# Hybrid decoder layer: second-half buffers placed anew, and part of their loads issued while the last head pair is computed

## The edit

Three things change; the arithmetic stays. (1) The second-half buffers get other SBUF places: x1_0, W_o weights (wog) and wple lie in the V buffer that the last head pair does not use (114 to 150 KB), six of the seven LN vectors in the K planes of head pairs 0 to 2 (82 to 106 KB), cw, cb and halo above all attention buffers. The up-projection ring, gT, pT, the seventh vector (b_ple_gate), gtmp and x1_1 stay over buffers still in use. (2) SyncE issues wog, x of window 0, the six vectors and wple once s_acc has reached 48 (head pairs 0 to 2 done), cw and cb at the program's start, and the ring, b_ple_gate and x of window 1 after s_norm 64. b_ple_gate gets a semaphore of its own, waited for at window 1. (3) W_o of the first two 128-token tiles is issued by PE once all masks are applied (banks 0 to 3), the other two after s_norm 64; the order of banks changes with it. The halo is cleared at the start.

```diff
@@ -180,18 +180,18 @@
 
     t0 = 82 * KB
     lnp = {nm: sb("lnp_" + nm, [128, D], F32, t0 + 4 * KB * i) for i, nm in enumerate(LNP)}
-    x1s = [sb("x1_%d" % i, [128, 4, D], F32, 110 * KB + 16 * KB * i) for i in range(2)]
-    gT = sb("gT", [128, NF, 512], BF16, 142 * KB)
-    pT = sb("pT_sb", [128, 2, 512], BF16, 164 * KB)
-    ring = [sb("ring%d" % i, [128, D], BF16, 166 * KB + 2 * KB * i) for i in range(NR)]
-    wog = [sb("wog%d" % i, [128, D], BF16, 186 * KB + 2 * KB * i) for i in range(8)]
-    wple = [sb("wple%d" % i, [128, D], BF16, 202 * KB + 2 * KB * i) for i in range(2)]
-    abuf = [sb("abuf%d" % i, [128, 520], F32, 206 * KB + 2080 * i) for i in range(2)]
-    cacc = [sb("cacc%d" % i, [128, 512], F32, 211 * KB + 2 * KB * i) for i in range(2)]
-    gtmp = [sb("gtmp%d" % i, [128, D], F32, 215 * KB + 4 * KB * i) for i in range(2)]
-    cw = sb("cw", [128, 3 * NF], F32, 223 * KB)
-    cb = sb("cb", [128, NF], F32, 223 * KB + 288)
-    halo = sb("halo", [128, NF, 2], F32, 223 * KB + 384)
+    gtmp = [sb("gtmp0", [128, D], F32, 110 * KB), sb("gtmp1", [128, D], F32, 219 * KB + 128)]
+    x1s = [sb("x1_0", [128, 4, D], F32, 114 * KB), sb("x1_1", [128, 4, D], F32, 151 * KB)]
+    wog = [sb("wog%d" % i, [128, D], BF16, 130 * KB + 2 * KB * i) for i in range(8)]
+    wple = [sb("wple%d" % i, [128, D], BF16, 146 * KB + 2 * KB * i) for i in range(2)]
+    gT = sb("gT", [128, NF, 512], BF16, 167 * KB)
+    pT = sb("pT_sb", [128, 2, 512], BF16, 189 * KB)
+    ring = [sb("ring%d" % i, [128, D], BF16, 191 * KB + 2 * KB * i) for i in range(NR)]
+    abuf = [sb("abuf%d" % i, [128, 520], F32, 211 * KB + 2080 * i) for i in range(2)]
+    cacc = [sb("cacc%d" % i, [128, 512], F32, 215 * KB + 128 + 2 * KB * i) for i in range(2)]
+    cw = sb("cw", [128, 3 * NF], F32, 223 * KB + 256)
+    cb = sb("cb", [128, NF], F32, 223 * KB + 256 + 288)
+    halo = sb("halo", [128, NF, 2], F32, 223 * KB + 256 + 384)
 
     G = attention_tiles()
     NG = len(G)
@@ -222,7 +222,7 @@
     s_sc, s_exp, s_mk, s_pv = (sem(n) for n in ("scored", "exped", "masked", "pv_done"))
     s_acc, s_rc, s_norm = (sem(n) for n in ("acc_done", "recip_done", "attn_done"))
 
-    s_lnp = sem("lnp_in")
+    s_lnp, s_bpl = sem("lnp_in"), sem("bpl_in")
     s_cw, s_cb, s_halo0 = (sem(n) for n in ("cw_in", "cb_in", "halo_zero"))
     s_ring = [sem("ring_in%d" % i) for i in range(NR)]
     s_wog = [sem("wog_in%d" % i) for i in range(8)]
@@ -508,16 +508,15 @@
                 ins.then_inc(s_wd, 1)
 
         pe.wait_ge(s_idf, 16)
-        pe.wait_ge(s_cg, 32)
+
+        pe.wait_ge(s_mk, 4 * NG)
+        wo(0, 0, 0)
+        wo(0, 1, 2)
         pe.wait_ge(s_norm, 64)
-        wo(0, 0, 4)
-        wo(0, 1, 6)
-        wo(0, 2, 0)
-        wo(0, 3, 2)
-        transposes(0, 0, 0, 4)
-        transposes(0, 1, 0, 6)
-        transposes(0, 2, 0, 0)
-        transposes(0, 3, 0, 2)
+        wo(0, 2, 4)
+        wo(0, 3, 6)
+        for tt in range(4):
+            transposes(0, tt, 0, 2 * tt)
         pe.wait_ge(s_wple[0], 16)
         pe.wait_ge(s_wple[1], 16)
         for w in range(NW):
@@ -676,7 +675,7 @@
         act.wait_ge(s_cb, 16)
         act.wait_ge(s_halo0, 1)
         for tt in range(4):
-            copy_T(0, tt, s_tr1, s_ct1, (4, 6, 0, 2)[tt])
+            copy_T(0, tt, s_tr1, s_ct1, 2 * tt)
         saved = ac.n
         for w in range(NW):
             for f in range(NF):
@@ -709,6 +708,7 @@
 
     def dve_program(dve):
         ch = Tick(nc, "dve_chain")
+        dve.memset(halo[:], 0.0).then_inc(s_halo0, 1)
         dve.wait_ge(s_invf, 16)
         dve.wait_ge(s_pos, 16)
         n = ch.up(dve.tensor_copy(out=rt[0][:], in_=pos_i[:]))
@@ -904,17 +904,17 @@
             dve.scalar_tensor_tensor(out=x1[:, tt, :], in0=x1[:, tt, :], scalar=2.0 * ALPHA, in1=gtmp[tt % 2][:],
                                      op0=ALU.mult, op1=ALU.add).then_inc(s_x3, 1)
 
-        dve.wait_ge(s_cg, 32)
-        dve.memset(halo[:], 0.0).then_inc(s_halo0, 1)
         dve.wait_ge(s_cw, 16)
-        dve.wait_ge(s_lnp, 16 * 7)
+        dve.wait_ge(s_lnp, 16 * 6)
         for tt in range(4):
-            add1(0, tt, (4, 6, 0, 2)[tt])
+            add1(0, tt, 2 * tt)
             meanvar(0, 0, tt, s_x1a)
             if tt:
                 affine(0, 0, tt - 1)
         affine(0, 0, 3)
         for w in range(NW):
+            if w == 1:
+                dve.wait_ge(s_bpl, 16)
             for f in range(NF):
                 n = NF * w + f
                 aj = f % 2
@@ -1083,6 +1083,8 @@
                 sp.dma_start(out=bsb[64 * hf:64 * (hf + 1), gp, :],
                              in_=bs_d[2 * gp + hf, :].partition_broadcast(64)).then_inc(s_lz, 16)
         sp.dma_start(out=identf[:], in_=ident_d).then_inc(s_idf, 16)
+        sp.dma_start(out=cw[:], in_=cw_d).then_inc(s_cw, 16)
+        sp.dma_start(out=cb[:], in_=cb_d).then_inc(s_cb, 16)
 
         for i, src in enumerate((rt[5], rt[6], rt[7])):
             sp.wait_ge(s_sin, i + 1)
@@ -1163,20 +1165,21 @@
                     sp.wait_ge(s_a, NF * uw + uc // 2 + 1)
             sp.dma_start(out=ring[m % NR][:], in_=tape[8 + c]).then_inc(s_ring[m % NR], 16)
 
-        sp.wait_ge(s_norm, 64)
+
+        sp.wait_ge(s_acc, 48)
         for i in range(4):
             sp.wait_ge(s_tape[i], 16 * (NCHUNK // 4))
         load_wo()
         for tt in range(4):
             load_x(0, tt)
-        for nm in LNP:
+        for nm in LNP[:6]:
             sp.dma_start(out=lnp[nm][:], in_=ln_d[nm][0, :].partition_broadcast(128)).then_inc(s_lnp, 16)
-        sp.dma_start(out=cw[:], in_=cw_d).then_inc(s_cw, 16)
-        sp.dma_start(out=cb[:], in_=cb_d).then_inc(s_cb, 16)
+        for k in range(2):
+            sp.dma_start(out=wple[k][:], in_=tape[82 + k]).then_inc(s_wple[k], 16)
+        sp.wait_ge(s_norm, 64)
         for m in range(NR):
             ring_load(m)
-        for k in range(2):
-            sp.dma_start(out=wple[k][:], in_=tape[82 + k]).then_inc(s_wple[k], 16)
+        sp.dma_start(out=lnp[LNP[6]][:], in_=ln_d[LNP[6]][0, :].partition_broadcast(128)).then_inc(s_bpl, 16)
         for tt in range(4):
             load_x(1, tt)
         m = NR
```

## The computation

```python
def reference(x, p, positions, w_in, ..., w_ple_in, ln3_g, ln3_b):   # x (8, 4096, 1024) f32
        h = x @ w_in[i]                       # [q | k | v] 8 heads of 64, [u | z] 8 gMLP groups of 64
        ...
        attn = _dilated_attention(q, k, v)    # (window, dilation) in (128,1), (512,4), (2048,16)
        gm = _chunked_gmlp(u, z, ln_z_g[i], ln_z_b[i], w_s[i], b_s[i])
        mix = jnp.concatenate([attn, gm], axis=-1) @ w_o[i]
        x = _layernorm(ALPHA * x + mix, ln1_g[i], ln1_b[i])
        a = _causal_dwconv(x @ w_ff_a[i], conv_w[i], conv_b[i])          # D_FF = 2816
        ff = (jax.nn.gelu(a, approximate=False) * (x @ w_ff_b[i])) @ w_ff_down[i]
        x = _layernorm(ALPHA * x + ff, ln2_g[i], ln2_b[i])
        gate = jax.nn.sigmoid(x @ w_ple_gate[i] + b_ple_gate[i])
        ple = gate * (p[i] @ w_ple_in[i])
        x = _layernorm(ALPHA * x + ple, ln3_g[i], ln3_b[i])
```

## Where the time went without the edit

| what | value |
|---|---|
| median of 3 runs (lowest to highest) | 2230.24 us (2223.67 to 2451.41) |
| profiled execution: time, span of its slowest core (core 6) | 2225.88 us, 2224.3 us |
| spans of the eight cores | 2188.5 to 2224.3 us |
| PE busy | 1973.1 us (89%) |
| DVE busy | 1264.0 us (57%) |
| ACT busy | 791.6 us (36%) |
| GpSimd busy | 234.9 us (11%) |
| DMA | 269.27 MB, mean 121 GB/s |

### Its profile

One profiled execution on the slowest core, in us unless ns is written; L12 is line 12 of the kernel. 1 busy time (PEld: TensorE's weight loads), 2 busy tenths in 40 slices (PEclk: granted clock), 3 DMA queues, 4 the chain that ended last, 5 costly groups with the idle time before them and its releaser, 6 DMA issues.

```text
span 2224.3 us, 35959 instructions; the slowest of 8 cores (2188.5 to 2224.3 us)
## 1 busy us (share of the span) xinstructions
PE 1973.1 (89%) x11504; PEld 1021.4 (46%) x11504; DVE 1264.0 (57%) x1695; ACT 791.6 (36%) x1447; POOL 234.9 (11%) x386
## 2 busy tenths in 40 slices
PE   3699999999999859989999998998998998998974
PEld 1244444677777624444444444444444444444332
DVE  1635444344444335658738838838838838838736
ACT  1122232666676505314314314314314314314401
POOL 2112122311000010010000000001001001001011
PEclk9899999786887769999999999999999999999987
DMA  9546644785400164444453553652553652653520
GB/s 148 91 66 94 95 79 70 123 139 90 83 2 1 26 218 133 115 151 144 136 180 104 179 178 95 185 184 87 190 183 84 198 179 81 204 166 100 156 67 38
DMA packets 178723, 269.27 MB, mean 121 GB/s; under 512 B 64944, under 2 KB 81584, under 8 KB 176944
## 3 DMA queue, kind: packets, MB, share of 16 engines
q1 hardware_dynamic: 162624, 228.49, 34.6%
q0 software_dynamic: 15920, 38.48, 13.1%
HBM read 284.01 MB, written 43.38 MB: 147 GB/s over the span
## 4 chain that ended last, share of the span: by engine, by line
PE 65%; DVE 15%; issue 9%; DMA 3%; ACT 3%; another core or an unknown queue 2%; SPq 1%; POOL 1%; DVEq 1%; POOLq 0%; ACTq 0%
PE ps L503 13%; PE ps L492 12%; PE ps L391 8%; PE ps L318 7%; PE ps L468 5%; PE ps L431 5%; PE ps L314 4%; DVE x L861 4%; PE ps L450 3%; PE ps L424 3%; DVE lnst L850 3%; DVE cacc L934 2%; PE ps L457 1%; ACT cacc L697 1%
## 5 line engine op out<-in xcount | busy, mean ns | idle before, releaser
L492 PE MATMUL ps<-CC,ring 128*128 128x512 bf16 x2816 | 648.5, 386 | 49.2 <-DVE gT L966 47.2
L492 PEld LDWEIGHTS ps<-CC,ring 128*128 128x128 bf16 x2816 | 276.7, 99 | 388.3 <-issue 82.8
L503 PE MATMUL ps<-ring,gT 128*128 128x512 bf16 x1408 | 305.4, 379 | 1.2 <-DVE gT L966 1.2
L704 ACT ACTIVATE cacc<-cacc 128x512 f32<-128x512 f32 x176 | 110.9, 630 | 432.4 <-DVE cacc L937 432.4
L694 ACT COPY abuf<-ps 128x512 f32<-128x512 f32 x176 | 102.7, 584 | 401.9 <-PE ps L492 401.9
L503 PEld LDWEIGHTS ps<-ring,gT 128*128 128x128 bf16 x1408 | 137.6, 98 | 167.6 <-issue 2.3
L641 ACT ACTIVATE PT<-ps 128x1024 bf16<-128x1024 f32 (+2 forms) x176 | 172.4, 997 | 104.8 <-PE ps L391 104.1
L391 PE MATMUL ps<-CC,KT 64*128 64x128 bf16 x1368 | 198.9, 315 | 9.1 <-ACT PT L641 6.1
L934 DVE SCALAR_TENSOR_TENSOR cacc<-abuf,cw,cacc 128x512 f32<-128x512 f32 x176 | 131.8, 749 | 122.7 <-ACT cacc L697 122.5
L1044 POOL TENSOR_SCALAR mvr<-mvr 128x1 f32<-128x1 f32 x96 | 43.0, 448 | 1302.9 <-DVE mvr L854 1302.9
L878 DVE SCALAR_TENSOR_TENSOR x<-x,ps 128x1024 f32<-128x1024 f32 x32 | 37.8, 1217 | 237.4 <-PE ps L503 237.4
(11 more groups left out here) (92 smaller groups left out, 1974.5 us busy)
## 6 DMA issues: line engine op xcount, KB each, us to landing
ring<-tape SPq DMA_DIRECT2D x528, 256.0 KB, 2.8
wog<-tape SPq DMA_DIRECT2D x112, 256.0 KB, 5.3
tape<-wch POOLq DMA_DIRECT2D x84, 256.0 KB, 13.3
x<-x SPq DMA_DIRECT2D x32, 512.0 KB, 5.4
out<-x SPq DMA_DIRECT2D x32, 512.0 KB, 4.0
XT<-xT POOLq DMA_DIRECT2D x8, 1024.0 KB, 21.5
VB<-vscr SPq DMA_DIRECT2D x16, 512.0 KB, 5.9
vscr<-vst SPq DMA_DIRECT2D x32, 128.0 KB, 4.8
```

Of the source, the lines that this page charges most:

```text
L492: ins = pe.matmul(ps[:, 2 * half + f % 2, :], lhsT=ring[m % NR][:, 128 * kc:128 * (kc + 1)], rhs=CC[:, kc, 512 * w:512 * (w + 1)], start=( ...
L503: ins = pe.matmul(ps[:, 2 * tt + hf, :], lhsT=gT[:, f, 128 * tt:128 * (tt + 1)], rhs=ring[m % NR][:, 512 * hf:512 * (hf + 1)], start=(f == ...
```

## A guess before measuring

Loads were taken to bound the kernel between attention and first up-projection; VectorE's start moving from 804.9 to 771 gains 34 us, little given back, so about 2228 becomes 2194 us, range 2182 to 2209.

## Measured

Run time went down by 1.3%.

The changed kernel takes 2206.74 us (median of 6 runs), the kernel before 2233.43 us (median of 6); the ratio is 0.9872, 95% interval 0.9841 to 0.9902. Two of the six runs of each kernel fell in a slower state of the chip (in those of the changed kernel four cores had a granted clock of 0.87 to 0.89), and the ratio leaves them out; the medians of the other four are 2231.0 and 2203.6 us. The change is clear of noise, 1.3% or about 28 us faster, and less than the 2% at which a change would be called faster. The profiled execution took 2209.79 us; its slowest core is core 3, with a span of 2208.3 us.

What follows compares the result with a forecast made beforehand.

Steps and rivals of the forecast that it cites:

- What bounded the stretch: Between attention and first up-projection: VectorE idle until 804.87 us, held last by the cw load, which landed 21.38 us after issue.
- That the loads fit beside the last head pair: Last head pair, about 692 to 769 us: about 7.5 MB at 215 GB/s takes 35 of the 77 us.
- When VectorE starts: After the attention: W_o of the first tile, 16 matmuls in 3.2 us, bounds VectorE's start at about 771 us.
- What stays behind it: VectorE's first addition to the first up-projection: a serial pass of 26.7 us that the change leaves as it is.
- The size of the sum: Whole kernel, slowest core: VectorE's start moves from 804.9 to 771, a gain of 34 us.
- the start of the sum: Whole kernel: the time before the change, taken as about 2228 us, from which the gain is subtracted.
- given back: Windows behind the stretch: little of the 34 us is lost again, since PE bounds them.
- The strongest way to slower: Last head pair: loads or denser matmuls disturb the attention's clock; wholly low loses some 55 us, about 2250; slower by over 2% 0.02.

## Review

### Why the prediction was right, and where its sum was too large

**What bounded the stretch: right.** The prediction said that between the attention and the first up-projection VectorE waited for loads, the last of them cw. Before the change it stood idle for 34.9 us there on the slowest core (core 6), from the last attention output to the landing of cw (VectorE's instructions of two lines with their first and last start, and what ended the idle time):

```profile
L831 DVE TENSOR_TENSOR CC<-ps,rc x64: 682/690/697, 411.5 to 769.1; 64x512 bf16<-64x512 f32 x64
...
L871 DVE SCALAR_TENSOR_TENSOR x<-x,ps x32: 1212/1220/1222, 804.9 to 1945.2; 128x1024 f32<-128x1024 f32 x32
...
  DMA cw<-cw: 34.9, 1
```

The main cause of the gain is that these loads are issued one head pair earlier: the time from the last attention output to the first up-projection fell from 59.0 us (mean of the eight cores, 53.8 to 64.0) to 29.3 us (29.2 or 29.3 on every core). With the changed kernel's loads alone put back behind the last output the stretch was 57.4 us again and the ratio to the kernel before 0.9984 (0.9969 to 0.9998), against 0.9872 (0.9841 to 0.9902) for the change as a whole. So neither the new layout as such, nor the early cw that VectorE seemed to wait for, nor the split of W_o (two of its four tiles ahead of the last attention output) makes the gain alone; without the early loads these three were worth 1.6 us together.

**That the loads fit beside the last head pair: right.** The prediction gave them 35 us of the 77 that it took this pair to last. On the slowest core after the change (core 3) the DMA engines were busy from about 693 to 725 us, and the last output came at 780.3. The Trainium skill, "DMA: Bandwidth & Descriptors", section Specifications, gives about 358 GB/s as what HBM allows one core; the changed kernel's traffic beside the attention ran at 333 GB/s over 14.4 us on core 1, below that. Single stretches of 5 us ran above it (404 GB/s on core 3, 795 to 800 us), so the figure was no bound there, and no run here shows that HBM was the limit.

**When VectorE starts: right.** Forecast was a start about 1.9 us after the last output, bound by W_o of the first tile; measured 780.28 to 782.28, 2.0 us, on core 3 and the same on every core. A tile of W_o took 3.5 us (14.02 us for four) where 3.2 was forecast, and VectorE's second addition waited 0.5 us for it. The split of W_o belongs to this: with the loads early and all of W_o after the last output, the stretch was 33.6 instead of 29.3 us. Of these 4.3 us some 2.7 are the later start and 1.6 the clock: PE had stood still for 2.5 us, and over the 6 us in which it ran the first tile the granted clock was 0.72 (part of the time at the lower level, 1.2 GHz), where in the changed kernel W_o went on at 1.00, the upper level (780 to 795 us).

**What stays behind it: right.** From VectorE's first addition to the first up-projection the prediction took 26.7 us as untouched; after the change it was 809.61 - 782.28 = 27.3 us, and 27.2 or 27.3 on every core, 0.6 us more than forecast.

**The size of the sum: 34 us forecast, about 28 measured.** By the medians the kernel went from 2233.43 to 2206.74 us, where the forecast had 2194 us: 5 of the 13 us between are the start of the sum (2228 us was taken), the rest is the size of the gain. There the term that was too large is the stretch before the change. It was read from core 6, the slowest core of one execution, where it was 62.4 us; over all cores it was 59.0, and on core 3 only 53.8, though the loads are the same. Why it varies stays open; that the cores' loads slow each other is likely and not shown. Taking 29.3 from 62.4 gives 33.1; taking it from the mean gives 29.7. The slowest core of the next execution need not be one with a long stretch. After the change it was core 3, whose stretch was 29.3 like all others', but whose first head pair, which the change does not touch, took 101.4 us from its first to its last output, where core 4 took 83.5. In it PE waited 19.6 us for loads of V out of DRAM, and on core 4 not at all (waits of core 3, 380 to 510 us: total us, times, longest us), and the granted clock was low for 45 us, on core 4 for 29:

```profile
PE ps L424 <- DMA VB<-vscr: 19.6, 2, 15.2
```

In this execution the four cores with 17.8 us or more of that wait took 98.0 to 101.4 us for the first head pair, and the other four, with 6.7 us at most, 83.5 to 88.5; the kernel before has the wait too, on cores 1 and 7 (18.2 and 13.8 us). That too is a wait for loads, and the change leaves it. So the gain is better reckoned with the mean over the cores than with the slowest one. Four kernels bear that out, each with the mean of its eight cores' spans over the executions compared (9 of before, 7, 4 and 4; those of the changed kernel ran in another session than the rest, and the medians of the kernel before in the two sessions agree within 1.3 us):

| kernel | stretch, mean us | spans, mean us | stretch less than before | span less than before |
|---|---|---|---|---|
| before | 59.0 | 2214.5 | | |
| loads back behind the last output | 57.4 | 2213.3 | 1.6 | 1.2 |
| before, loads reordered, each waited for at its first use | 43.1 | 2199.0 | 15.9 | 15.5 |
| changed kernel | 29.3 | 2186.7 | 29.7 | 27.8 |

What the stretch loses the span loses, within 2 us. A single execution hides this: in the two profiled ones the mean span fell by only 18.1 us (2207.0 to 2188.9), because the changed kernel had reached its last attention output 8.5 us later there, with more of the wait for V in it (10.1 against 4.0 us in the mean of the cores). In the windows behind the stretch little or nothing is given back: from the first up-projection to the end the profiled executions took 1388.5 us before and 1391.7 after (means of the cores), with the loads put back late 1392.2, and this differs by some 10 us among the cores of one execution.

**The strongest way to slower did not come.** The prediction feared that loads beside the attention would cost it its clock or its pace, and priced the last head pair wholly at the low clock at 55 us more. That price was too high: it takes the pair's 77 us as run at the full clock, but of the 86.4 us that core 6 took from the last output of one pair to that of the next, 40.5 us were at the low level already, and the other 45.9 at the prediction's 160 against 92 matmuls come to 34 us more. The last head pair took 82.8 us on a core of the changed kernel, with 97 GB/s in it; 82.8 us without any such loads at the same granted clock of 0.84; and 82.8 us with the loads doubled, at 186 GB/s. It varied between cores from 81.1 to 87.5 us, and that went by the time at the lower of the two clock levels (1.2 GHz): 24 to 26 us of it gave 81.1 to 82.9 us, 31 to 37 us 84.7 to 86.2, 40 to 41 us 86.1 to 87.5, with and without traffic. Nor did the traffic bring more of the low level: in the mean of the eight cores of one execution each the pair took 83.1 us (kernel before), 84.7 (loads put back late) and 86.3 (loads reordered) without these loads, 84.8 and 84.5 with them (changed kernel, and that with all of W_o late) and 84.2 with the loads doubled.

**The same gain, cut in two.** Reordering the loads of the kernel before and waiting for each where it is first used, with nothing issued earlier, took 15.9 us off the stretch (ratio 0.9935, 0.9909 to 0.996). The old kernel made VectorE wait for all seven vectors and cw before its first addition, which needs only x and W_o's output. About half of the 29.7 us was that; the other half needed the early issue, and so the new layout that makes room for it. What is left, 29.3 us, is mostly VectorE's serial pass over four tiles; no run here tried to shorten it.

### What to carry to other kernels

Where one stage's loads wait for the last buffer of the stage before, sort them twice: by which buffer each really overlies, and by when its data is first used. The first allows an early issue beside a stage that leaves the DMA engines idle, which cost that stage nothing here (82.8 us with the loads and without, at the same clock; the Trainium skill, "DMA: Bandwidth & Descriptors", section Rules for kernel authors, says to issue a DMA early and wait for it late, and these runs agree); the second takes needless waits out without moving a buffer, and gave half of the gain. Price such a wait over all cores and not from the slowest one, and look there for what made that core the slowest: here it was another wait for loads, in the first head pair. In a chain of waits do not take the load named last for the cause: with cw out of the group, another load of it ended the wait after 34.2 us.

### What the runs showed of the hardware

- DMA traffic of 333 GB/s into SBUF did not slow PE, VectorE or ScalarE measurably: 136 matmuls, 12 VectorE and 12 ScalarE instructions in 14.4 us, as at 2 GB/s.
- Where the granted clock took the same course, the attention took the same time to about 0.1 us: four cores of the changed kernel, with 26 us at the lower level in the last head pair, took 82.8 us each, and so did cores of two other kernels. With 40 to 41 us at the lower level it was 86.1 to 87.5.
- A pause of PE of 2.5 us ahead of W_o went with a granted clock of 0.72 over the next 6 us; without the pause it stayed at 1.00.
- Besides 1.00 and 0.50 a granted clock of 0.81 occurs: for 158 us, between 1035 and 1197 us, on cores 4 and 5 of one execution, and on no other core of it.
